# Strassen's seven products for three of eight weight halves in the down groups of two MLP quarters, and a later load of the last norm's weight

## The chip, the cores and the metric

One core of a Trainium2 chip runs one decoder layer as one program. The metric is the device time of that program in microseconds (us). PE is TensorE, DVE is VectorE, ACT is ScalarE, POOL is GpSimd, and SP issues nearly all the DMAs.

## What is computed

The layer has 256 tokens, a model width of 2048 and an MLP width of 8192, all in float32. Only the MLP is touched by the change:

```
h = rms_norm(x, norm2_g[l]) * (1.0 + sc2) + sh2
x = x + g2 * (jnp.square(jax.nn.relu(h @ w_mlp1[l])) @ w_mlp2[l])
...
return rms_norm(x, final_g)
```

`w_mlp1` is 2048 x 8192 and `w_mlp2` is 8192 x 2048. The gate `g2` is itself a row of 2048 numbers made from 16 blocks of a modulation matrix, and `final_g` is the weight of the last norm.

## The kernel before

**Two parts for each number.** A float32 operand is split into a high part of type f32r (a copy by ACT) and a low part (the rest, a subtraction by DVE). A product takes three matmuls: high by high, high by low, low by high. So each weight passes through ACT (`weight_hi`) and DVE (`weight_lo`) before PE uses it.

**Quarters, groups, halves.** The MLP is cut into four quarters of 2048 hidden features. A quarter has eight groups (`i` from 0 to 7): four *up* groups, each of which makes 512 of the quarter's hidden features for all tokens, and four *down* groups (`cg` = `i` - 4), each of which adds the quarter's share to 512 of the 2048 output columns. A group takes eight *halves* (`j`): a half is 256 rows of the weight by its 512 columns, lying in SBUF as two row tiles of 128 x 512. In an up group (`merged_rows`) a half is 16 matmuls, eight of 512 columns and eight of 256. In a down group (`token_rows`) a half is 12 matmuls of 512 columns: two row tiles, two token tiles of 128, three matmuls each, with the tokens' values as the stationary operand and the weights streaming past them. Each matmul has its own weight load (PEld).

**Buffers and order.** Weights arrive as blocks of 1 MB (two halves) in four buffers `raw`; SP loads the next block into a buffer when DVE has done both halves of the last one (`lo_done`). The parts of a half lie in one of four buffers, `w_hi[j % 4]` and `w_lo[j % 4]`, so ACT may start on half `j` only when PE has done half `j` - 4 (`pe_half`), and PE starts a half when `lo_done` has counted it. Every engine works through its list in program order. `mlp_quarter` is the list of ACT, and another of that name that of DVE: for each group and half it names what is done beside the weights: `copy_rest`, `up_sum`, `cast_up` and `up_rest` finish an up group (relu, square, split into `u_hi` and `u_lo`), `down_sum` adds a finished down group from PSUM to `y`, and `gate2_row` adds one block of the gate to `acc[0]`. The blocks of the gate come through the two buffers `mod_raw`.

**PSUM.** There are two halves of PSUM, `quad[0]` and `quad[1]`, of 2048 columns each. An up group fills one of them; a down group fills 1024 columns, `pair[cg]`, so two down groups share a `quad`. Quarter 0 is written out apart; quarters 1 and 2 run in a loop on PE and ACT; quarter 3 is followed by the gate, the residual and the last norm.

```
pe.wait_ge(u_ready, q * 4 + (j // 2 + 1))
pe.wait_ge(lo_done, g * 8 + (j + 1))
...
act.wait_ge(pe_half, g * 8 + j - 3)
...
if j == 4 and i >= 5 and not final:
    down_sum(q, i - 5)
...
if i < 4 and j == 3:
    gate2_row(q, i)
```

Of the kernel before, what the change touches and what calls it, by code (L numbers as in the profile page):

```python
# [7 lines left out]
P = 128  # L8
# [187 lines left out]

def relu_half(i):
    return 32 + 2 * i
# [10 lines left out]
def build(nc, x_d, c_d, wmod_d, bcol_d, bmod_d, n1_d, n2_d, fg_d, main_d, tail_d, bf_d, wck_d, wcv_d, pos_d,  # L209
# [3 lines left out]
    bias_scratch = nc.dram_tensor("bias_scratch", (NNSA, BPAD), f32, kind="Internal").ap()  # L213

    ctx = ExitStack()
    with ctx:
# [12 lines left out]
        mod_at = nc.sbuf_base - 16 * D  # L229
# [53 lines left out]
        def in_hold(name, start, shape, dt=f32):  # L283
# [69 lines left out]
                          for i, part in enumerate(("hi", "lo")))  # L353
        end_hi = [in_hold(f"end_hi{i}", 4 * K * i, [P, 2 * GW], f32r) for i in range(4)]
# [130 lines left out]
        acc_split = sem("acc_split")  # L485

        N_SMALL = 7

# [54 lines left out]
        def _(sp):  # L543
# [115 lines left out]
            sp.wait_ge(evac_dve, 4)  # L659
            sp.dma_start(acc[1][:, :], fg_d.to_broadcast([P, D])).then_inc(fg_in, 16)  # L660
            with sp.Fori(1, QUARTERS) as q:
                mlp_loads(q)
            for tt in range(TT):
# [9 lines left out]
        def _(pool):  # L673
# [40 lines left out]

            for s in range(2):
# [11 lines left out]
                pool.dma_start(a[0:1, :], bmod_d[s:s + 1, :]).then_inc(acc_init[s], 16)  # L727


        @block.scalar  # L730
        def _(act):
# [43 lines left out]
            def weight_hi(g, j, width=GW, end=False):  # L775
# [5 lines left out]
                A(dst[:, 0:2 * width], block_half(raw, j, width), ACT.Copy).then_inc(hi_done, 1)  # L781

# [267 lines left out]
            def mlp_quarter(q, final=False):  # L1050
                for i in range(8):
                    g = q * 8 + (G_MLP + i)
                    for j in range(HALVES):
# [3 lines left out]
                        if j == 6 and 1 <= i <= 4:  # L1057
                            cast_up(q, i - 1)
                        if final and (i, j) in ((6, 3), (6, 7)):
# [38 lines left out]
        def _(pe):  # L1098
# [25 lines left out]
            def token_rows(par, j, k, kk, a_hi, a_lo, begin, end, width=GW, tiles=range(TT), weights=None):  # L1124

                for tt in tiles:
# [5 lines left out]
                    mm(out, t_hi, hi, start=begin, stop=False)  # L1132
                    mm(out, t_hi, lo, start=False, stop=False)  # L1133
                    last = mm(out, t_lo, hi, start=False, stop=end)  # L1134
# [11 lines left out]
            def down_group(q, cg, gates=False):  # L1146

                g = q * 8 + (G_MLP + 4 + cg)
                for j in range(HALVES):
# [6 lines left out]
                    for kk in range(2):  # L1156
                        k = 2 * j + kk
                        last = token_rows(cg, j, k, kk, u_hi, u_lo, k == 0, k == KT - 1)
                    last.then_inc(pe_half, 1)
# [941 lines left out]

# [212 lines left out]
```

## Time and profile before

| | |
|---|---|
| device time, median of 3 runs | 1203.36 us (1203.27 to 1203.5) |
| the profiled execution's own time | 1203.75 us |
| its span, from the first to the last instruction | 1202.0 us |
| mean granted share of TensorE's clock | 0.982 |
| PE busy | 1153.5 us, 96% of the span |
| DVE busy | 898.1 us, 75% |
| ACT busy | 609.1 us, 51% |

The profiled execution's time is 1.75 us over its span, which is what lies around the program. A busy PE is one with a matmul in its pipeline: consecutive matmuls overlap in the records, so how fast it works is read from the distance of their starts, not from the length of one.

### The profile page before, as it was taken

To read this page: it belongs to the slowest core of one execution; us is meant where nothing else is said; L and a number is where in the kernel's file an instruction comes from. 1 tells how busy PE (TensorE), PEld (TensorE's weight loads), DVE (VectorE), ACT (ScalarE), POOL (GpSimd) and SP (SyncE) were. 2 spreads that over 40 slices of the span, in tenths; PEclk is the share of its full clock that TensorE was granted. 3 is DMA by queue.
4 is the path that set the end of the run, shared out by engine and by line. 5 is a ranking of instruction groups with operands and counts; after the bars stand their busy time and mean duration, and the time that the engine had idled before them with its cause. 6 is when DMAs were issued, how large, how long until landed. Compare 5 with 4: busy or idle time off the path is not lost.

```text
span 1202.0 us, 17358 instructions
## 1 busy us (share of the span) xinstructions
PE 1153.5 (96%) x6811; PEld 1004.2 (84%) x6811; DVE 898.1 (75%) x1025; ACT 609.1 (51%) x887; POOL 13.0 (1%) x31
## 2 busy tenths in 40 slices
PE   4998999989999998999999999999999999999996
PEld 4898988978887777999788888888888888888885
DVE  5998989999889988996766666545666545667674
ACT  6655447876754546444433444333444333445452
POOL 2000000000000000000000000000000000000000
PEclk7998999999989998999999999999999999999999
DMA  9999997547947797976666665456664556665441
GB/s 377 420 420 420 421 361 271 176 164 277 302 175 280 279 305 267 381 308 246 245 239 230 260 221 202 178 186 239 242 235 181 183 200 242 234 224 179 171 175 70
DMA packets 46872, 306.11 MB, mean 255 GB/s; under 512 B 6412, under 2 KB 8280, under 8 KB 10584
## 3 DMA queue, kind: packets, MB, share of 16 engines
q1 hardware_dynamic: 44304, 301.53, 66.8%
q10 hardware_dynamic: 1896, 2.64, 0.7%
q0 software_dynamic: 608, 1.07, 0.5%
q8 instruction: 43, 0.70, 0.2%
q14 instruction: 21, 0.17, 0.0%
HBM read 303.10 MB, written 2.12 MB: 254 GB/s over the span
## 4 chain that ended last, share of the span: by engine, by line
PE 71%; DVE 13%; ACT 6%; DMA 6%; issue 4%; SPq 0%; DVEq 0%; ACTq 0%
PE quad L1118 14%; PE quad L1132 12%; PE quad L1134 12%; PE quad L1133 12%; PE quad L1120 8%; PE quad L1108 4%; PE quad L1110 4%; PE quad L1109 4%; DMA mod_raw<-in_w_mod 3%; DVE w_lo L1610 3%; DMA first_raw<-in_w_mod 2%; DVE mod_raw L1617 2%; ACT w_hi L781 2%; ACT conv_p L821 2%; DVE conv_y L1717 1%
## 5 line engine op out<-in xcount | busy, mean ns | idle before, releaser
L1610 DVE TENSOR_TENSOR w_lo<-raw,w_hi 128x1024 fp32r<-128x1024 f32 (+1 forms) x372 | 446.2, 1207 | 249.5 <-ACT w_hi L781 248.7
L781 ACT ACTIVATE w_hi<-raw 128x1024 fp32r<-128x1024 f32 (+1 forms) x372 | 387.6, 1046 | 424.4 <-PE quad L1134 222.1
L1118 PE MATMUL quad<-act,w_hi 128*128 128x512 f32 x768 | 266.4, 390 | 0.0
L1108 PE MATMUL quad<-act,w_hi 128*128 128x256 f32 x760 | 216.1, 284 | 9.0 <-DVE w_lo L1610 6.9
L1120 PE MATMUL quad<-act,w_lo 128*128 128x256 f32 x768 | 216.6, 282 | 0.0
L1109 PE MATMUL quad<-act,w_hi 128*128 128x256 f32 x760 | 213.8, 281 | 0.0
L1110 PE MATMUL quad<-act,w_lo 128*128 128x256 f32 x760 | 213.7, 281 | 0.0
L1132 PE MATMUL quad<-w_hi,u_hi 128*128 128x512 f32 x496 | 196.3, 396 | 0.6 <-DVE u_lo L2074 0.6
L1134 PE MATMUL quad<-w_hi,u_lo 128*128 128x512 f32 x496 | 196.2, 396 | 0.0
L1133 PE MATMUL quad<-w_lo,u_hi 128*128 128x512 f32 x496 | 196.2, 395 | 0.0
L1118 PEld LDWEIGHTS quad<-act,w_hi 128*128 128x128 f32 x768 | 144.2, 188 | 30.3
L1108 PEld LDWEIGHTS quad<-act,w_hi 128*128 128x128 f32 x760 | 144.7, 190 | 12.0 <-issue 9.1
L1120 PEld LDWEIGHTS quad<-act,w_lo 128*128 128x128 f32 x768 | 145.1, 189 | 0.1
L1109 PEld LDWEIGHTS quad<-act,w_hi 128*128 128x128 f32 x760 | 144.7, 190 | 0.2
L1110 PEld LDWEIGHTS quad<-act,w_lo 128*128 128x128 f32 x760 | 144.5, 190 | 0.0
L1132 PEld LDWEIGHTS quad<-w_hi,u_hi 128*128 128x128 f32 x496 | 93.2, 188 | 23.5 <-DVE u_lo L2074 1.2
L1134 PEld LDWEIGHTS quad<-w_hi,u_lo 128*128 128x128 f32 x496 | 93.2, 188 | 22.6
L1133 PEld LDWEIGHTS quad<-w_lo,u_hi 128*128 128x128 f32 x496 | 93.2, 188 | 22.3
L1617 DVE CUSTOM_DVE_ANT_0 mod_raw<-mod_raw,acc 128x2048 f32<-128x2048 f32 x40 | 91.4, 2287 | 15.3 <-ACT acc L757 7.9
L1628 DVE SCALAR_TENSOR_TENSOR acc<-mod_raw,c_act,acc 128x2048 f32<-128x2048 f32 x32 | 75.0, 2345 | 0.0
L844 ACT ACTIVATE score<-score,neg_max 128x128 f32<-128x128 f32 x72 | 31.9, 444 | 53.9 <-DVE neg_max L1745 53.9
L821 ACT ACTIVATE conv_p<-conv_in,convw 128x256 f32<-128x256 f32 x108 | 45.9, 497 | 8.9 <-DVE conv_y L1717 8.9
(313 smaller groups left out, 1187.9 us busy)
## 6 DMA issues: line engine op xcount, KB each, us to landing
raw<-in_w_main SPq DMA_DIRECT2D x184, 1024.0 KB, 4.8
mod_raw<-in_w_mod SPq DMA_DIRECT2D x72, 1024.0 KB, 6.7
first_raw<-in_w_mod SPq DMA_DIRECT2D x14, 1024.0 KB, 14.6
late_raw<-in_w_mod SPq DMA_DIRECT2D x10, 1024.0 KB, 7.7
x_a<-in_x SPq DMA_DIRECT2D x2, 1024.0 KB, 6.9
bias_t<-bias_scratch ACTq DMA_DIRECT2D x1, 1536.0 KB, 16.2
raw<-in_w_tail SPq DMA_DIRECT2D x4, 352.0 KB, 8.5
x<-in_x SPq DMA_DIRECT2D x2, 512.0 KB, 7.8
```

The costliest lines, as they stand in the source:

```text
L781: A(dst[:, 0:2 * width], block_half(raw, j, width), ACT.Copy).then_inc(hi_done, 1)
L1108: mm(out, hi, act_hi[:, k, :], start=begin and m % 2 == 0, stop=False, skip_group_check=True)
L1109: mm(out, hi, act_lo[:, k, :], start=False, stop=False, skip_group_check=True)
L1110: last = mm(out, lo, act_hi[:, k, :], start=False, stop=end, skip_group_check=True)
L1118: mm(out, w_hi[j % 4][:, cols], act_both[:, k, :, :].rearrange("p h t -> p (h t)"), start=begin, stop=False, skip_group_check=True)
L1120: last = mm(out[:, 0:S], w_lo[j % 4][:, cols], act_hi[:, k, :], start=False, stop=end, skip_group_check=True)
L1132: mm(out, t_hi, hi, start=begin, stop=False)
L1133: mm(out, t_hi, lo, start=False, stop=False)
L1134: last = mm(out, t_lo, hi, start=False, stop=end)
L1610: TTn(lo[:, 0:2 * width], block_half(raw, j, width), hi[:, 0:2 * width].bitcast(f32), ALU.subtract)\
L1617: v.tensor_tensor_reduce(out=src[:, :], in0=src[:, :], in1=acc[0][:, :], scale=1.0, scalar=0.0, op0=ALU.mult, op1=ALU.add, accum_out=m_col ...
L1628: STT(out, src[:, :], c_act[:, bass.ds(k, 1)], out, ALU.mult, ALU.add).then_inc(mod_step, 1)
```

## The change

In the down groups of quarters 1 and 2, halves 1, 3 and 5 are computed in Winograd's form of Strassen's scheme. Such a half is a product of 256 tokens x 256 hidden features by 256 x 512 weights. Each matrix is cut into 2 x 2 blocks (tokens 128 x 128, weights 128 x 256). Seven products of sums of blocks take the place of eight. The sums of the hidden features (`token_sums`, then split in `sums_hi` and `sums_lo`) are made once for each of three up groups, those of the weights (`weight_sums`, split in `combined_hi` and in the second part of `split_lo`) for each such half. Three of the seven products go straight into the ordinary sums of the group (`plain`). The other four are of use to more than one block of the result and are added up apart (`mixed`); they are collected over both quarters in a buffer `shared` and added to `y` once, in quarter 3 (`shared_sums`, five instructions in the first three up groups).

With this go the following: a down group of these quarters fills a whole `quad` (1024 columns `plain`, 1024 `mixed`), and the two alternate; `split_sum` adds both parts; the sums of weights lie where `mod_raw` is, so the gate's blocks are loaded later in a group, the first two of a quarter behind a wait on PE; the sums of features lie in `acc[1]` and in `early_at`, so `final_g` is loaded into `acc[1]` in quarter 3; `shared` lies where `x2` (the residual) was, so `x2` is written to DRAM in quarter 0 and read back in quarter 3 (2 MB each way); POOL clears `shared`; the loop over quarters of SP and DVE is written out. The first two column blocks of the weights in such a half change places in the input.

```diff
+        shared = at("shared", 16 * K, [P, 4, 2 * GW])
+        t_sum, t_hi, t_lo = split_parts("t", [mod_at + 4 * D * i for i in range(2)], 2 * GW)
+        s_sum, s_hi, s_lo = split_parts("s", [early_at, acc_at, acc_at + 8 * GW], GW)
...
                         weights(q * 8 + (G_MLP + i), r)
-                        if i < 4 and r == 1:
+                        if q == QUARTERS - 1 and (i, r) == (3, 3):
+                            sp.wait_ge(shared_used, 1)
+                            sp.dma_start(x2[:, :, :].rearrange("p t n -> p (t n)"), x2_scratch[:, :])\
+                                .then_inc(x2_back, 16)
+                        if i < 4 and r == 3:
+                            if i < 2:
+                                sp.wait_ge(pe_half, half_end(q, -1, SPLIT_HALVES[-1]))
+                            if q == QUARTERS - 1 and i == 2:
+                                sp.dma_start(acc[1][:, :], fg_d.to_broadcast([P, D])).then_inc(fg_in, 16)
                             modulation(q * 4 + (5 * KT + i), i % 2)
...
+                if n == 20:
+                    sp.wait_ge(x2_sum, 4)
+                    sp.wait_ge(last_sum, 1)
+                    sp.dma_start(x2_scratch[:, :], x2[:, :, :].rearrange("p t n -> p (t n)")).then_inc(x2_saved, 16)
...
+                nc.gpsimd.memset(shared[:, :, :], 0.0).then_inc(shared_zero, 1)
...
+            def combined_hi(q, i, j):
+                n = split_of(i - 4, j)
+                act.wait_ge(t_made, q * 4 * N_SPLIT + (n + 1 - 4 * N_SPLIT))
+                A(t_hi[n % 2][:, :], t_sum[n % 2][:, :], ACT.Copy).then_inc(t_cast, 1)
...
+                        elif i >= 4 and j in SPLIT_HALVES and not final:
+                            split_hi(q, i, j)
+                            combined_hi(q, i, j)
...
+            def split_half(q, cg, j):
...
+                pe.wait_ge(s_split, q * N_SPLIT + (j // 2 + 1 - N_SPLIT))
+                product(mixed[0], a11, b11, first)
+                product(plain[0], a12, b21)
+                product(plain[1], s4, b22)
+                pe.wait_ge(t_done, q * 4 * N_SPLIT + (n + 1 - 4 * N_SPLIT))
+                product(mixed[1], s2, t2)
+                product(mixed[2], s1, t1, first)
+                product(mixed[3], s3, t3)
+                return product(plain[2], a22, t4)
...
-                        pe.wait_ge(evac_dve, q * 4 + (2 + 2 * par))
+                        pe.wait_ge(evac_dve, q * 4 + (3 + par))
...
-                    pe.wait_ge(up_used, q * 4 + (3 + cg // 2))
-                    down_group(q, cg)
+                    if cg < 2:
+                        pe.wait_ge(up_used, q * 4 + (3 + cg))
+                    else:
+                        pe.wait_ge(evac_dve, q * 4 + (4 + cg - 1))
+                    split_group(q, cg)
...
+            def split_sum(q, cg):
...
+                TTn(shared[:, cg, :], shared[:, cg, :], bank[:, 2 * GW:4 * GW], ALU.add).then_inc(shared_sum, 1)
+                TTn(y[:, :, cols], y[:, :, cols], bank[:, 0:2 * GW].rearrange("p (t n) -> p t n", t=TT), ALU.add)\
+                    .then_inc(evac_dve, 1)
...
+            def weight_sums(q, i, j):
+                n = split_of(i - 4, j)
+                g = q * 8 + (G_MLP + i)
+                dve.wait_ge(raw_full[j // 2], (g + 1) * 16)
+                if j < SPLIT_HALVES[2]:
+                    if i > 4:
+                        dve.wait_ge(pe_half, half_end(q, i - 1, j + 2))
+                else:
+                    dve.wait_ge(pe_half, half_end(q, i, SPLIT_HALVES[0]))
...
+                link(TTn(view(t_sum[n % 2][:, :], [[HW, 2], [1, HW]]), view(half, [[3 * HW, 2], [1, HW]]),
+                         view(half, [[-HW, 2], [1, HW]], HW), ALU.subtract))
+                link(TTn(t2, half[:, 3 * HW:4 * HW], t1, ALU.subtract))
+                TTn(t4, half[:, 2 * HW:3 * HW], t2, ALU.subtract).then_inc(t_made, 1)
...
+            def split_lo(q, i, j):
...
+                TTn(w_lo[j % 4][:, HW:4 * HW], block_half(raw, j, GW)[:, HW:4 * HW],
+                    w_hi[j % 4][:, HW:4 * HW].bitcast(f32), ALU.subtract).then_inc(lo_done, 1)
+                dve.wait_ge(t_cast, q * 4 * N_SPLIT + (n + 1 - 4 * N_SPLIT))
+                TTn(t_lo[n % 2][:, :], t_sum[n % 2][:, :], t_hi[n % 2][:, :].bitcast(f32), ALU.subtract).then_inc(t_done, 1)
...
                     for j in range(HALVES):
+                        split = not final and i >= 4 and j in SPLIT_HALVES
+                        if not final and i >= 4 and j + 1 in SPLIT_HALVES[0:2]:
+                            weight_sums(q, i, j + 1)
+                        if split and j == SPLIT_HALVES[2]:
+                            weight_sums(q, i, j)
+                        if final and (i, j) in ((0, 6), (1, 2), (1, 4), (2, 2), (2, 4)):
+                            next(sharing)
...
                         if j == 4 and i >= 5 and not final:
-                            down_sum(q, i - 5)
+                            split_sum(q, i - 5)
```

A low part `t_lo` is written over its sum `t_sum`, and there are two such pairs of buffers for the twelve split halves of a quarter; that is what the waits on `pe_half` in `weight_sums` guard.

**PE, half 1 of the first down group of a quarter, before.** `u_hi` and `u_lo` are the hidden features.

```order
L1155 REGISTER_ALU [waits u_ready]
L1132 MATMUL quad<-w_hi,u_hi 128x512 [waits lo_done]
L1133 MATMUL quad<-w_lo,u_hi 128x512
L1134 MATMUL quad<-w_hi,u_lo 128x512
L1132 MATMUL quad<-w_hi,u_hi 128x512
L1133 MATMUL quad<-w_lo,u_hi 128x512
L1134 MATMUL quad<-w_hi,u_lo 128x512
```

The same half with the change, up to its fourth product:

```order
L1263 ISA [waits lo_done]
L1259 MATMUL quad<-w_hi,u_hi 128x256 [waits s_split]
L1260 MATMUL quad<-w_lo,u_hi 128x256
L1261 MATMUL quad<-w_hi,u_lo 128x256
L1259 MATMUL quad<-w_hi,u_hi 128x256
L1260 MATMUL quad<-w_lo,u_hi 128x256
L1261 MATMUL quad<-w_hi,u_lo 128x256
L1259 MATMUL quad<-w_hi,s_hi_121 128x256
L1260 MATMUL quad<-w_lo,s_hi_121 128x256
L1261 MATMUL quad<-w_hi,s_lo_124 128x256
L1267 ISA
L1259 MATMUL quad<-t_hi_114,s_hi_121 128x256 [waits t_done]
```

Twelve matmuls of 512 columns have become 21 of 256, with a wait on `s_split` at the start and one on `t_done` after nine of them.

**DVE, from the first down group of a quarter into the second, before.** Every `w_lo` row is the low part of one half.

```order
L2089 TENSOR_TENSOR u_lo<-relu,u_hi 128x1024 [waits u_cast]
L1610 TENSOR_TENSOR w_lo<-raw,w_hi 128x1024 [waits hi_done] x6
L2100 TENSOR_TENSOR y<-y,quad 128x2x512 [waits evac_dve,pe_half]
L1610 TENSOR_TENSOR w_lo<-raw,w_hi 128x1024 [waits hi_done] x8
L2100 TENSOR_TENSOR y<-y,quad 128x2x512 [waits evac_dve,pe_half]
```

With the change, halves 2 to 5 of the second down group:

```order
L1739 TENSOR_TENSOR w_lo<-raw,w_hi 128x1024 [waits hi_done]
L2280 TENSOR_TENSOR w_lo<-raw,w_hi 128x768 [waits hi_done]
L2283 TENSOR_TENSOR t_lo_116<-t_sum_112,t_hi_114 128x1024 [waits t_cast]
L2238 TENSOR_TENSOR shared<-shared,quad 128x1024 [waits evac_dve,shared_zero,pe_half]
L2239 TENSOR_TENSOR y<-y,quad 128x2x512
L1739 TENSOR_TENSOR w_lo<-raw,w_hi 128x1024 [waits hi_done]
L2270 TENSOR_TENSOR t_sum_113<-raw 128x512 [waits pe_half,raw_full2]
L2272 TENSOR_TENSOR t_sum_113<-raw,t_sum_113 128x256 [waits dve_c]
L2273 TENSOR_TENSOR t_sum_113<-raw,t_sum_113 128x256 [waits dve_c]
L2280 TENSOR_TENSOR w_lo<-raw,w_hi 128x768 [waits hi_done]
L2283 TENSOR_TENSOR t_lo_117<-t_sum_113,t_hi_115 128x1024 [waits t_cast]
```

A split half has five instructions on DVE in place of one, the sum of a group two in place of one, and the sums of half 5 wait on PE (`pe_half`).

## Rows read from the trace of the kernel before

**Rows 1.** The page: span; busy time and share of engines; shares of the last chain.

```profile
span 1202.0 us, 17358 instructions
PE 1153.5 (96%) x6811; PEld 1004.2 (84%) x6811; DVE 898.1 (75%) x1025; ACT 609.1 (51%) x887; POOL 13.0 (1%) x31
PE 71%; DVE 13%; ACT 6%; DMA 6%; issue 4%; SPq 0%; DVEq 0%; ACTq 0%
```

**Rows 2.** Busy time by stretch: quarter 1's up and down groups, quarter 2's up groups.

```profile
core 0: us, PE busy (x) PEld busy (x) DVE busy (x) ACT busy (x) POOL busy (x), PEclk, DMA share, GB/s
655.91:744.66 88.75, 88.75 (x513) 78.67 (x512) 59.12 (x46) 39.57 (x38) 0.00 (x0) 1.00 0.61 224
744.66:834.26 89.60, 89.60 (x387) 72.14 (x385) 45.96 (x38) 35.79 (x34) 0.00 (x0) 1.00 0.55 201
834.26:923.02 88.76, 88.76 (x513) 78.67 (x512) 59.12 (x46) 39.57 (x38) 0.00 (x0) 1.00 0.61 224
```

**Rows 3.** Timeline of PE (start, length): first and thirteenth matmul of a down group.

```profile
744.66 0.40 PE L1132 MATMUL quad<-w_hi,u_hi 128*128 128x512 f32 x1
...
747.46 0.40 PE L1132 MATMUL quad<-w_hi,u_hi 128*128 128x512 f32 x1
```

**Rows 4.** Timeline of PE, quarter 0: matmuls of 256 columns, 24 starts apart.

```profile
535.38 0.28 PE L1108 MATMUL quad<-act,w_hi 128*128 128x256 f32 x1
...
538.17 0.28 PE L1108 MATMUL quad<-act,w_hi 128*128 128x256 f32 x1
```

**Rows 5.** Timeline of the weight loads in the same stretch.

```profile
540.04 0.19 PEld L1110 LDWEIGHTS quad<-act,w_lo 128*128 128x128 f32 x1
540.16 0.19 PEld L1108 LDWEIGHTS quad<-act,w_hi 128*128 128x128 f32 x1
```

**Rows 6.** All waits, 655.91 to 1012.62: us in total, times, longest us.

```profile
DVE w_lo L1610 <- ACT w_hi L781: 146.3, 102, 1.7
ACT w_hi L781 <- PE quad L1134: 105.9, 62, 1.8
ACT w_hi L781 <- PE quad L1120: 88.8, 58, 1.8
ACT u_hi L1033 <- DVE relu L2083: 11.3, 8, 1.6
```

**Rows 7.** Timeline of DVE: 1024 wide; the second needs the first.

```profile
684.00 1.21 DVE L2081 TENSOR_TENSOR relu<-relu,quad 128x1024 f32<-128x1024 f32 x1
685.24 1.23 DVE L2083 SCALAR_TENSOR_TENSOR relu<-relu 128x1024 f32<-128x1024 f32 x1
686.38 1.22 DVE L1610 TENSOR_TENSOR w_lo<-raw,w_hi 128x1024 fp32r<-128x1024 f32 x1
```

**Rows 8.** Timeline of DVE: 512 wide, then 2048 wide, with what follows each.

```profile
544.79 0.68 DVE L1698 TENSOR_TENSOR act<-h_f,act 128x512 fp32r<-128x512 f32 x1
545.39 1.22 DVE L1610 TENSOR_TENSOR w_lo<-raw,w_hi 128x1024 fp32r<-128x1024 f32 x1
...
836.75 2.35 DVE L1628 SCALAR_TENSOR_TENSOR acc<-mod_raw,c_act,acc 128x2048 f32<-128x2048 f32 x1
839.01 1.21 DVE L2100 TENSOR_TENSOR y<-y,quad 128x1024 f32<-128x1024 f32 x1
```

**Rows 9.** Timeline of ACT and DVE: both parts of a down group's half 7.

```profile
756.06 1.06 ACT L781 ACTIVATE w_hi<-raw 128x1024 fp32r<-128x1024 f32 x1 [1.65 <-PE quad L1134]
...
757.15 1.22 DVE L1610 TENSOR_TENSOR w_lo<-raw,w_hi 128x1024 fp32r<-128x1024 f32 x1 [1.29 <-ACT w_hi L781]
```

**Rows 10.** The page: DMA issues, size of one, median us from issue to landing.

```profile
raw<-in_w_main SPq DMA_DIRECT2D x184, 1024.0 KB, 4.8
mod_raw<-in_w_mod SPq DMA_DIRECT2D x72, 1024.0 KB, 6.7
```

**Rows 11.** Groups of POOL: the largest memset.

```profile
L725 POOL MEMSET acc<- 128x2048 f32 x2 | 3.6, 1802 | 100.9 <-DVE m_col L1617 100.9
```

More of the change, by code:

```diff
@@ L727, in _ @@
                 pool.dma_start(a[0:1, :], bmod_d[s:s + 1, :]).then_inc(acc_init[s], 16)
+                if s:
+                    shared_zeros()
         @block.scalar
@@ L1131, in token_rows @@
                     t_hi, t_lo = a_hi[:, k, tt * P:(tt + 1) * P], a_lo[:, k, tt * P:(tt + 1) * P]
-                    mm(out, t_hi, hi, start=begin, stop=False)
-                    mm(out, t_hi, lo, start=False, stop=False)
-                    last = mm(out, t_lo, hi, start=False, stop=end)
+                    mm(out, t_hi, hi, start=begin, stop=False, skip_group_check=True)
+                    mm(out, t_hi, lo, start=False, stop=False, skip_group_check=True)
+                    last = mm(out, t_lo, hi, start=False, stop=end, skip_group_check=True)
                 return last
@@ new lines, in split_group @@
+            def split_group(q, cg):
+                g = q * 8 + (G_MLP + 4 + cg)
+                for j in range(HALVES):
+                    pe.wait_ge(u_ready, q * 4 + (j // 2 + 1))
+                    pe.wait_ge(lo_done, g * 8 + (j + 1))
+                    if j in SPLIT_HALVES:
+                        last = split_half(q, cg, j)
+                    else:
+                        for kk in range(2):
+                            k = 2 * j + kk
+                            last = token_rows(2 * (cg % 2), j, k, kk, u_hi, u_lo, k == 0, k == KT - 1)
@@ new lines, in token_sums @@
+            def token_sums(q, i):
+                dve.wait_ge(up_square, q * 4 + (i - 3))
+                r4 = relu[:, :].rearrange("p (k t) -> p k t", k=4)
+                a11, a21, a12, a22 = (r4[:, 2 + k, tt * P:(tt + 1) * P] for k, tt in ((0, 0), (0, 1), (1, 0), (1, 1)))
+                s1, s3, s2, s4 = (s_sum[i][:, m * P:(m + 1) * P] for m in range(4))
+                link(TTn(s1, a21, a22, ALU.add))
+                TTn(s3, a11, a21, ALU.subtract)
+                link(TTn(s2, s1, a11, ALU.subtract))
+                TTn(s4, a12, s2, ALU.subtract).then_inc(s_made, 1)
@@ new lines, in shared_sums @@
+            def shared_sums():
+                parts = shared[:, :, :].rearrange("p g (m n) -> p g m n", m=4)
+                m1, m6, m5, m7 = (parts[:, :, m, :] for m in range(4))
+                y4 = y[:, :, :].rearrange("p t (g n) -> p t g n", g=4)
+                dve.wait_ge(shared_sum, 4 * len(SPLIT_QUARTERS))
+                dve.wait_ge(evac_dve, 4 * QUARTERS)
+                link(TTn(m6, m6, m1, ALU.add))
+                yield
+                link(TTn(m7, m7, m6, ALU.add))
+                yield
+                link(TTn(y4[:, 0, :, :], y4[:, 0, :, :], shared[:, :, 0:GW], ALU.add))
+                yield
+                y5 = y4.rearrange("p t g (h n) -> p t g h n", h=2)
+                link(TTn(y5[:, 1, :, :, :], y5[:, 1, :, :, :], view(shared[:, :, :], [[2 * GW, 4], [0, 2], [1, HW]], 3 * HW),
+                         ALU.add))
+                yield
+                last = y5[:, :, :, 1, :]
+                TTn(last, last, view(shared[:, :, :], [[0, TT], [2 * GW, 4], [1, HW]], 2 * HW), ALU.add)\
+                    .then_inc(shared_used, 1)
+                dve.wait_ge(shared_used, 1)
+                yield
@@ L2146, in mlp_quarter @@
                             weight_lo(N_GROUPS - 1, END_ORDER[j], last=j)
+                        elif split:
+                            split_lo(q, i, j)
                         else:
```

104 lines of the change are left out of this document (95 added, 9 removed).

## The prediction

> **What bounds the kernel now.** I read the page first: PE is busy for 96% of the span and holds 71% of the chain that ended last [rows 1]. That is a mean over very different stages, so next comes the table by stretch for the quarters that the change touches [rows 2]: there PE is busy for the whole of every stretch, at a granted clock of 1.00 (the 2.4 GHz level), while DVE is busy for 59.1 of 88.75 us in the up groups and 46.0 of 89.6 in the down groups, and ACT for 39.6 and 35.8. Third, the list of waits of these 357 us [rows 6]: it has four rows, and PE waits in none of them. DVE waits for ACT's high parts and ACT waits for PE, which frees one of four buffers per half. So the stretch is as long as PE's list of matmuls, and DVE and ACT have to be looked at only for whether they stay ahead.
>
> A busy PE can still work at different speeds, so the price of a matmul is read from distances of starts. In a down group twelve matmuls of 512 columns, one half, take 747.46 - 744.66 = 2.80 us [rows 3]; 32 such halves make the 89.60 of the stretch. Where matmuls have 256 columns, 24 of them take 538.17 - 535.38, 2.80 us to the rounding [rows 4]: 0.1167 us each, half the price of a 512 one.
>
> How far ahead the other two are: ACT begins half 7 of that down group at 756.06, right after PE has done half 3 (744.66 + 4 x 2.80 = 755.86), and DVE is done with it at 758.37 [rows 9]. PE starts it at 744.66 + 7 x 2.80 = 764.26. The lead is 5.9 us.
>
> **PE's part.** There are 2 quarters x 4 down groups x 3 halves = 24 split halves. Each has 21 matmuls of 256 columns (7 products, 3 matmuls each) in place of 12 of 512: 21 x 0.1167 = 2.45 for 2.80 us, 0.35 less. 24 x 0.35 = **8.4 us**. Each split half also has two more waits on PE (on `s_split` and `t_done`). From below they cost nothing: both stretches of [rows 3, 4] run over the boundary of a half, with its waits, without a longer distance. From above, each lets PE's pipe run dry for one weight load, 0.19 us [rows 5]: 48 x 0.19 = 9.1, the whole gain. I take nothing, since the boundary is the same kind of wait in the same list.
>
> Nine more weight loads per split half are hidden as well: in the stretch of 256 columns each matmul has a load of its own, the loads last 0.19 us and begin 0.12 apart [rows 5], and still the matmuls start 0.117 apart. The Trainium skill speaks against that: the page "TensorE: Matmul & The Clock Gate", section "The mechanism", says that a weight load overlaps with matmuls in flight only if it goes to another row group of the array. Here all loads fill all 128 rows, and this case's trace disagrees with it. By that rule a split half would pay for 21 loads where it paid for 12, and the change would lose; by the rows it gains the 8.4.
>
> **DVE's part.** What it pays for one instruction, from start to next start: 1024 wide 1.14 us, 1.24 if the next one needs its result [rows 7]; 512 wide 0.60 and 2048 wide 2.26 [rows 8]. A line through these gives 0.33 for 256 wide and 0.87 for 768, and 0.10 more where the next one needs it. `weight_sums` is then 0.70 + 0.43 + 0.33 = 1.46, `split_lo` 0.87 + 1.14 = 2.01: a split half costs DVE 3.47 us in place of 1.14. A down group from the second on: 5 x 1.14 + 3 x 3.47 + 2 x 1.14 (`split_sum`) = 18.4 us. The first has no `split_sum` but `up_sum` (1.24 + 1.14) and `up_rest` (1.14): 19.6. PE takes 5 x 2.80 + 3 x 2.45 = 21.35 for a group. So DVE is hidden with 1.8 to 3 us to spare per group, where before it had some 12. No row has the new shapes. From below their price is the above; from above, each of 256 wide costs as much as a 512 one that is waited for (0.70): 20.3 and 21.5, still about PE's time. I take the line, since the sum into `relu`, which reads PSUM with a stride, costs as much as the plain 1024 ones [rows 7].
>
> ACT has 768 and 1024 columns in place of 1024 in a split half. Even at 1.06 for each [rows 9] that is 11 x 1.06 = 11.7 of 21.35.
>
> **The tightest place** is half 5 of a quarter's first down group, since its sums may only be written once PE has done half 1, and `up_sum`, the low part of half 5 and `up_rest` stand behind them in DVE's list. From the start of the group: PE has done half 1 at 2.80 + 2.45 = 5.25; the low part of half 4, ahead in the list, is done at about 2.80 + 1.06 + 1.22 = 5.1. Sums to 6.7, `up_sum` to 9.1, low part of half 5 to 10.0, `t_lo` to 11.2, `up_rest` to 12.3, low part of half 6 to 13.5. PE wants half 5 at 3 x 2.80 + 2 x 2.45 = 13.3, its `t_lo` nine matmuls later at 14.35, and half 6 at 15.75. The smallest margin is 2.2 us.
>
> **The rest, at nothing, with its cover.** In three up groups `token_sums` and `sums_lo` are four instructions of 128 and one of 512 columns, at most 4 x 0.70 + 0.60 = 3.4 us on top of 59.1 / 4 = 14.8 of 22.2. In quarter 3 `shared_sums` is 2 x 1.24 + 3 x 2.36 = 9.6 us over three up groups; where it comes thickest (third group, halves 2 to 5: four low parts, two of these sums, the gate's block, `up_sum`: 13.9 us, while PE runs 4 x 2.77 = 11.1) it uses 2.8 of the 5.9 us of lead.
>
> SP: a block of the gate is loaded when DVE has done the group before, right behind a block of weights, and lands 6.7 us later [rows 10]; DVE wants it after four more halves, 11.1 us. For the first of a quarter SP waits until PE has done half 5 of the last group, 2.9 us after DVE has done that group (PE needs 5.25 from the end of half 3, ACT and DVE 2.4), which leaves 1.5. Behind it in SP's queue stands the next block of weights, which waits for DVE's second half, later than that anyway. In quarter 3 the 2 MB of `x2` come ahead of the fourth block: 6.7 + 2 x 1.9 (6.7 - 4.8 for each further MB) = 10.5 at the least, 6.7 + 2 x 4.8 = 16.3 at the most, against 11.1. In the worst case DVE is 5.2 late and the lead is used up: 1 to 2 us once. I take nothing, nearer to the pair that was seen. The write of `x2` pushes a block of weights back by at most 2 x 4.8, to 14.4 after its issue; ACT wants it six halves after, at 16.6. POOL's memset, 4096 wide, is 2 x 1.8 = 3.6 us [rows 11] and is waited for a quarter later. `final_g` is wanted in the sixth group of quarter 3. Cover gone, `final_g` would be one load of 4.8 us.
>
> **The sum.** 1203.75 (profiled) - 8.4 = 1195.35; that run was 0.39 over the median of 1203.36, so the median should be **1195.0 us**, 0.7% less.
>
> **The rivals.**
> - *PE waits in half 5.* The chain above is late by more than its 2.2 us, from waits between DVE, ACT and PE that I have counted too low. Against it: each link in [rows 7, 9] takes 0.04 us at most beyond the work. A wait of x per group gives 1195.0 + 8x: 1199.0 at 0.5.
> - *PE's pipe runs dry at the new waits.* With half the upper price, 48 x 0.095 = 4.6: 1199.6; with all of it 1204.1, no change. Against it stands the boundary in [rows 4].
> - *DVE becomes the bound (slower).* Place: the down groups of quarters 1 and 2, where 12.7 of its 18.4 us are new work. PE waits once a group costs DVE over 21.35, and the change loses once it costs more than the 22.4 of before, that is if the new work costs 16.7, 1.31 times its price. At 1.5 times a group is 24.75: 8 x 2.35 = 18.8 more, 1222. For it: views in two pieces, one of them walked backwards, an operand in PSUM, sums written in place. Against it: the price in [rows 7].
> - *The weight loads come to show (slower).* If each matmul of a split half had to wait for its own load, 21 x 0.19 = 3.99 in place of 2.80: 24 x 1.19 = 28.6 more, 1232. It is the skill's rule in "The mechanism" as this kernel would meet it; [rows 4, 5] speak against it.
>
> **How the numbers follow.** Forecast 0.78 (own range 1194.0 to 1196.5), wait in half 5 0.07, dry pipe 0.06, DVE the bound 0.06, loads 0.03. The range 1193.8 to 1199.6 holds the forecast, a wait of up to half a microsecond per group and the lower half of the dry pipe, some 0.87. What a measurement of this kernel can tell from no change is about 0.2%, 2.4 us. Faster by more than that: 0.78 + 0.06 + 0.03 = 0.87; slower: the last two and a tail of the others, 0.09; between: 0.04.
>
> **What would show it.** Right: in quarters 1 and 2 the down stretch is 4 x 21.35 = 85.4 us long, PE busy throughout; matmuls of a split half start 0.117 apart, also across `t_done`; DVE is busy for some 75 us of such a stretch, with ACT or PE still ending its waits; the up groups keep 88.75. Wrong: a row in which PE waits for `t_lo`, `u_lo` or `w_lo`; a larger distance inside a split half; DVE without idle time; or, in quarter 3, PE waiting for `w_lo` behind the gate's fourth block.

## The result and the profile after

The changed kernel takes **1195.15 us**, median of 4 runs (1193.96 to 1195.41); the kernel before took 1203.43 on the same chip (4 runs). The ratio is 0.9928, 95% interval 0.9916 to 0.994. The forecast was 1195.0, faster. The profiled execution took 1195.41, with a span of 1193.7. Of the runs told of below one, of e8_four_halves, took 2476.64 us; its kernel's ratio is that of the other five runs.

The page of the changed kernel: span, busy time, shares of the last chain.

```profile
span 1193.7 us, 17736 instructions
PE 1143.4 (96%) x7027; PEld 1007.7 (84%) x7027; DVE 978.6 (82%) x1164; ACT 629.9 (53%) x917; POOL 16.6 (1%) x32
PE 70%; DVE 13%; ACT 6%; DMA 6%; issue 4%; SPq 0%; DVEq 0%; ACTq 0%
```

Beside [rows 1], DVE has 80 us more work and PE 10 us less. The shares of the chain hardly move, so the page alone does not say where the time came from. Busy time by stretch does (quarter 1's up and down groups, then quarter 2's):

```profile
core 0: us, PE busy (x) PEld busy (x) DVE busy (x) ACT busy (x) POOL busy (x), PEclk, DMA share, GB/s
655.05:743.80 88.75, 88.75 (x514) 78.67 (x513) 66.69 (x68) 42.20 (x42) 0.00 (x0) 1.00 0.62 228
743.80:829.62 85.82, 85.82 (x494) 74.92 (x493) 73.25 (x83) 43.89 (x45) 0.00 (x0) 1.00 0.57 205
829.62:918.37 88.75, 88.75 (x514) 78.67 (x512) 67.82 (x69) 42.20 (x42) 0.00 (x0) 1.00 0.61 227
918.37:1004.19 85.82, 85.82 (x494) 74.93 (x493) 73.26 (x83) 43.91 (x45) 0.00 (x0) 1.00 0.58 205
```

The up groups keep their 88.75 to the hundredth, with 8 us more DVE work in them. A down stretch has gone from 89.60 [rows 2] to 85.82: 2 x 3.78 = **7.56 us**. PE is still busy throughout at a granted clock of 1.00, and DVE's busy time has risen from 46.0 to 73.3 with 12.6 us left idle. The waits of these two quarters (us in total, times, longest us):

```profile
ACT w_hi L840 <- PE quad L1202: 75.1, 48, 1.8
DVE w_lo L1739 <- ACT w_hi L840: 52.4, 40, 1.6
ACT w_hi L840 <- PE quad L1216: 31.3, 24, 1.8
ACT w_hi L847 <- PE quad L1261: 19.9, 14, 1.4
ACT t_hi L853 <- DVE t_sum L2273: 13.4, 8, 1.9
...
DVE t_lo L2283 <- ACT t_hi L853: 1.5, 6, 0.3
...
DVE t_sum L2270 <- PE quad L1261: 0.5, 2, 0.2
```

As in [rows 6], no row has PE as the one that waits. The last row is the guard on half 5's sums: DVE waited there twice, a quarter of a microsecond each time. The row above it, DVE waiting for `t_hi`, comes once in each group but the first.

Now a split half on PE (start, length): its first matmul, the three around the wait on `t_done`, and the first one of the next half.

```profile
746.59 0.28 PE L1259 MATMUL quad<-w_hi,u_hi 128*128 128x256 f32 x1
...
747.54 0.28 PE L1261 MATMUL quad<-w_hi,s_lo 128*128 128x256 f32 x1
747.66 0.28 PE L1259 MATMUL quad<-t_hi,s_hi 128*128 128x256 f32 x1
747.78 0.28 PE L1260 MATMUL quad<-t_lo,s_hi 128*128 128x256 f32 x1
...
749.08 0.40 PE L1214 MATMUL quad<-w_hi,u_hi 128*128 128x512 f32 x1
```

The wait on `t_done` stands between 747.54 and 747.66, a distance like the others. The 21 matmuls take 749.08 - 746.59 = 2.49 us. The stretch gives it more finely: 85.82 less 20 halves of 2.80 leaves 29.82 for twelve split ones, 2.485 us each and 0.1183 for a matmul, where the prediction had 0.1167. The saving is 0.315 us per half, and twelve of them are the stretch's 3.78.

The tight place, half 5 of the first down group (the group begins at 743.80), on DVE:

```profile
749.36 0.69 DVE L2270 TENSOR_TENSOR t_sum<-raw 128x512 f32<-128x512 f32 x1 [0.24 <-PE quad L1261]
750.08 0.42 DVE L2272 TENSOR_TENSOR t_sum<-raw,t_sum 128x256 f32<-128x256 f32 x1
750.54 0.42 DVE L2273 TENSOR_TENSOR t_sum<-raw,t_sum 128x256 f32<-128x256 f32 x1
750.89 1.21 DVE L2210 TENSOR_TENSOR relu<-relu,quad 128x1024 f32<-128x1024 f32 x1
752.13 1.23 DVE L2212 SCALAR_TENSOR_TENSOR relu<-relu 128x1024 f32<-128x1024 f32 x1
753.28 0.95 DVE L2280 TENSOR_TENSOR w_lo<-raw,w_hi 128x768 fp32r<-128x768 f32 x1
754.14 1.22 DVE L2283 TENSOR_TENSOR t_lo<-t_sum,t_hi 128x1024 fp32r<-128x1024 f32 x1
755.28 1.22 DVE L2218 TENSOR_TENSOR u_lo<-relu,u_hi 128x1024 fp32r<-128x1024 f32 x1
756.41 2.36 DVE L1739 TENSOR_TENSOR w_lo<-raw,w_hi 128x1024 fp32r<-128x1024 f32 x2
```

The sums cost 750.89 - 749.36 = 1.53 us (priced at 1.46), the two low parts 755.28 - 753.28 = 2.00 (2.01). From the group's start the sums are done at 7.1, `w_lo` of half 5 at 10.4, `t_lo` at 11.6, the low part of half 6 at about 13.8: each 0.3 to 0.4 later than in the prediction's chain, most of it because the sums begin at 5.56 where 5.25 was put. PE wants half 6 at 15.86, so the margin was 2.0 us where 2.2 was forecast.

DVE's longest wait for a DMA in quarter 3 is the one for the gate's fourth block, which lands behind the 2 MB of `x2`:

```profile
1076.62 2.35 DVE L1757 SCALAR_TENSOR_TENSOR acc<-mod_raw,c_act,acc 128x2048 f32<-128x2048 f32 x1 [3.29 <-DMA mod_raw<-in_w_mod]
```

It is 3.3 us late, between the prediction's bounds of -0.6 and 5.2, and inside the 5.9 us of lead [rows 9]: no wait of PE follows.

### The profile page after: what moved, and what is told of

It reads as the page before. It is cut to its first block, busy times and chain, and to the rows that moved or that the text cites. A ratio compares the mean times of both kernels' runs of the same rounds, so it can differ in the third digit from the quotient of the medians.

```text
span 1193.7 us, 17736 instructions
## 1 busy us (share of the span) xinstructions
PE 1143.4 (96%) x7027; PEld 1007.7 (84%) x7027; DVE 978.6 (82%) x1164; ACT 629.9 (53%) x917; POOL 16.6 (1%) x32
## 4 chain that ended last, share of the span: by engine, by line
PE 70%; DVE 13%; ACT 6%; DMA 6%; issue 4%; SPq 0%; DVEq 0%; ACTq 0%
PE quad L1200 15%; PE quad L1214 10%; PE quad L1215 10%; PE quad L1216 10%; PE quad L1202 8%; PE quad L1190 4%; PE quad L1192 4%; PE quad L1191 4%; DMA mod_raw<-in_w_mod 3%; DVE w_lo L1739 3%; DMA first_raw<-in_w_mod 2%; DVE mod_raw L1746 2%; PE quad L1260 2%; PE quad L1259 2%; PE quad L1261 2%
## 5 line engine op out<-in xcount | busy, mean ns | idle before, releaser
L840 ACT ACTIVATE w_hi<-raw 128x1024 fp32r<-128x1024 f32 (+1 forms) x348 | 361.2, 1044 | 333.7 <-PE quad L1216 146.5
L1739 DVE TENSOR_TENSOR w_lo<-raw,w_hi 128x1024 fp32r<-128x1024 f32 (+1 forms) x348 | 416.0, 1205 | 142.4 <-ACT w_hi L840 141.0
L1214 PE MATMUL quad<-w_hi,u_hi 128*128 128x512 f32 x400 | 158.3, 396 | 0.6 <-DVE u_lo L2203 0.6
L1216 PE MATMUL quad<-w_hi,u_lo 128*128 128x512 f32 x400 | 158.2, 396 | 0.0
L1215 PE MATMUL quad<-w_lo,u_hi 128*128 128x512 f32 x400 | 158.2, 396 | 0.0
L1216 PEld LDWEIGHTS quad<-w_hi,u_lo 128*128 128x128 f32 x400 | 75.1, 188 | 18.1
L1214 PEld LDWEIGHTS quad<-w_hi,u_hi 128*128 128x128 f32 x400 | 75.1, 188 | 18.1 <-DVE u_lo L2203 1.2
L1215 PEld LDWEIGHTS quad<-w_lo,u_hi 128*128 128x128 f32 x400 | 75.2, 188 | 16.9
```

Source lines behind the costliest of these rows:

```text
L1214: mm(out, t_hi, hi, start=begin, stop=False, skip_group_check=True)
L1215: mm(out, t_hi, lo, start=False, stop=False, skip_group_check=True)
L1216: last = mm(out, t_lo, hi, start=False, stop=end, skip_group_check=True)
L1739: TTn(lo[:, 0:2 * width], block_half(raw, j, width), hi[:, 0:2 * width].bitcast(f32), ALU.subtract)\
```

## The experiments

**My theory.** All of the gain is the split halves' matmuls, priced by their distance of starts. The new waits, the weight loads and DVE's work are hidden, and the other edits are worth nothing. **The rivals.** The rest of the change gives or takes something; the longer distance (0.1183) is the cost of the new waits, of the operands or of the loop that they stand in; DVE is close to becoming the bound. "Down" is the length of quarter 1's and quarter 2's down stretch in the profiled execution.

| kernel | median us (runs) | before | ratio, 95% interval | down |
|---|---|---|---|---|
| the change | 1195.15 (4) | 1203.43 | 0.9928 [0.9916, 0.994] | 85.82, 85.82 |
| e1_no_split_half | 1203.36 (11) | 1203.32 | 0.9997 [0.9988, 1.0006] | 89.59, 89.59 |
| e2_one_quarter | 1199.75 (6) | 1203.32 | 0.997 [0.9957, 0.9982] | 85.83, 89.59 |
| e3_narrow | 1204.28 (10) | 1203.32 | 1.0009 [0.9999, 1.0018] | 90.08, 90.08 |
| e4_one_wait | 1196.31 (4) | 1203.32 | 0.9943 [0.9927, 0.9958] | 85.83, 85.82 |
| e5_order | 1195.36 (4) | 1203.43 | 0.9929 [0.9914, 0.9943] | 85.83, 85.82 |
| e6_dve_one_more | 1195.72 (4) | 1203.43 | 0.9935 [0.992, 0.9949] | 85.82, 85.83 |
| e7_dve_three_more | 1242.63 (4) | 1203.43 | 1.0317 [1.03, 1.0334] | 108.95, 108.98 |
| e8_four_halves | 1196.42 (6) | 1203.43 | 0.9935 [0.9922, 0.9948] | 86.20, 86.19 |
| e9_four_but_first | 1193.06 (6) | 1203.65 | 0.9913 [0.9897, 0.9929] | 84.89, 84.88 |
| e10_weights_stationary | 1203.7 (1) | 1203.65 | one run | 89.60, 89.59 |
| e11_change_again | 1195.76 (5) | 1203.32 | 0.9937 [0.9923, 0.995] | 85.82, 85.82 |
| e12_thirty_again | 1193.7 (5) | 1203.32 | 0.9921 [0.9907, 0.9934] | 84.89, 84.89 |

### All but the split halves: e1_no_split_half

```diff
-                    if j in SPLIT_HALVES:
-                        last = split_half(q, cg, j)
-                    else:
-                        for kk in range(2):
+                    for kk in range(2):
...
-                TTn(shared[:, cg, :], shared[:, cg, :], bank[:, 2 * GW:4 * GW], ALU.add).then_inc(shared_sum, 1)
+                TTn(shared[:, cg, :], shared[:, cg, :], shared[:, cg, :], ALU.add).then_inc(shared_sum, 1)
```

The high, low and combined parts of these halves go too. Kept are the memset, the way of `x2` out and back, the later gate, the second sum of a group, `final_g`'s new place.

> All of the change but the split halves: the 24 halves are ordinary ones of 12 matmuls of 512 columns again; the way of x2 through DRAM, the later loads of the gate's blocks and of final_g, the alternating halves of PSUM, the sums of hidden features, split_sum and shared_sums (over zeros) stay. Theory (the gain is PE's shorter list and nothing else; the rest is hidden): the median of before, 1203.4 us, within 0.5, and down stretches of 89.6 us. Rival (something else in the change gives or costs time): over 0.8 us off 1203.4; if the split halves really brought the forecast 8.4 and the rest cost some of it, 1203.8 or more.

Measured: 1203.36 against 1203.32, with down stretches of 89.59. The interval leaves the rest of the change no more than about a tenth of a per cent either way (-1.4 to 0.7 us). The gain is the split halves'.

### The split halves in one quarter: e2_one_quarter

```diff
-                    if j in SPLIT_HALVES:
+                    if j in SPLIT_HALVES and q in ONE_QUARTER:
...
-            with pe.Fori(1, QUARTERS - 1) as q:
+            for q in SPLIT_QUARTERS:
```

`ONE_QUARTER` is (1,); ACT's list is written out in the same way, so waits are on constants there and on PE.

> Split halves in quarter 1 alone, 12 in place of 24; PE's and ACT's lists of the two quarters written out. Theory (each split half is worth the same): half of the gain, 1203.4 - 4.1 = 1199.3 us, with one down stretch of 85.8 us and one of 89.6. Rival (PE's distance in split halves is longer than 0.1167 us because PE runs them in a loop with register instructions): the one stretch is 85.4 us with the lists written out.

Measured: 1199.75, 3.57 below before; the split quarter's down stretch is 85.83 and the other's 89.59. The gain is in proportion to the quarters, and the distance inside a split half stays 0.118 with the lists written out: the loop and its registers are not what makes it longer.

### Narrow matmuls without the sums: e3_narrow and e10_weights_stationary

Both kernels drop the split halves and run the same three halves of a group as 24 matmuls of 256 columns, in the two possible roles. In e3_narrow the token columns are loaded into the array and the weights stream through, as in the change:

```diff
+                        mm(out, t_hi, hi, start=False, stop=False, skip_group_check=True)
+                        mm(out, t_hi, lo, start=False, stop=False, skip_group_check=True)
+                        last = mm(out, t_lo, hi, start=False, stop=False, skip_group_check=True)
```

In e10_weights_stationary the weights are loaded and the token columns stream, as in [rows 4]:

```diff
+                    mm(out, hi, u_hi[:, k, :], start=False, stop=False, skip_group_check=True)
+                    mm(out, hi, u_lo[:, k, :], start=False, stop=False, skip_group_check=True)
+                    last = mm(out, lo, u_hi[:, k, :], start=False, stop=False, skip_group_check=True)
```

> As the kernel without split halves, but halves 1, 3 and 5 are computed in 24 matmuls of 256 columns in place of 12 of 512, with the same operands and results. It asks why a matmul of a split half took 0.1183 us and not 0.1167. Theory (it lies with narrow matmuls that have tokens as the stationary operand): 24 x 0.1183 = 2.84 us per half, a down stretch of 90.1 us, 1204.3 in all. Rival (it lies with the operands of the seven products, the sums): 2.80 us, 89.6, 1203.4. Both: nothing is lost to the twelve further weight loads.

> As the kernel with narrow matmuls in halves 1, 3 and 5, but the operands change roles: the weights are loaded and the hidden features of both token tiles stream past them, 24 matmuls of 256 columns. The sums of these halves then belong to the transposed product, so this run is only for its distances. Theory (the longer distance lies with the role: tokens loaded, weights streaming): 0.1167 us, a down stretch of 89.6. Rival (it lies with where in SBUF these operands are, or with the place in the program): 0.1185, 90.1, as before.

PE in e3_narrow, first matmul of a narrow half and of the next half:

```profile
746.54 0.28 PE L1247 MATMUL quad<-w_hi,u_hi 128*128 128x256 f32 x1
...
749.38 0.40 PE L1211 MATMUL quad<-w_hi,u_hi 128*128 128x512 f32 x1
```

The same in e10_weights_stationary (the operand that streams is named first):

```profile
747.29 0.28 PE L1245 MATMUL quad<-u_hi,w_hi 128*128 128x256 f32 x1
...
750.09 0.40 PE L1211 MATMUL quad<-w_hi,u_hi 128*128 128x512 f32 x1
```

24 matmuls take 2.84 us in the one role, 0.1183 each, and 2.80 in the other, 0.1167 each. The stretches say the same: 90.08 against 89.59, which is 0.49 for 12 halves, 0.0017 for a matmul. So the longer distance comes neither from Strassen's sums nor from their waits: these matmuls pay it without either, and no longer pay it when the operands change roles. With the roles, what streams changes as well: `w_hi` and `w_lo`, buffers that ACT and DVE fill anew for each half, or `u_hi` and `u_lo`, which lie ready. These runs do not tell the two apart, and the cause stays open. Nor does the role alone set the price: in the up groups, where the weights are loaded too, a matmul of 512 columns and one of 256 take 88.75 / 256 = 0.3467 us together, less than the 0.2333 + 0.1167 of the rows above.

### One wait fewer in the middle, another order: e4_one_wait and e5_order

In e4_one_wait PE waits on `t_done` at the start of the split half and not after nine matmuls:

```diff
                 pe.wait_ge(s_split, q * N_SPLIT + (j // 2 + 1 - N_SPLIT))
+                pe.wait_ge(t_done, q * 4 * N_SPLIT + (n + 1 - 4 * N_SPLIT))
...
-                pe.wait_ge(t_done, q * 4 * N_SPLIT + (n + 1 - 4 * N_SPLIT))
```

> The wait on t_done stands at the start of a split half, ahead of the first product, in place of after the third. Theory (its arrival has 3 us to spare, and the wait itself costs nothing): 1195.2 us, as with the change, and distances of 0.118 us. Rival (the wait in the middle makes the longer distance): 2.45 us per split half and 1194.3.

Measured: down stretches of 85.83 and 85.82, the change's to the hundredth. A wait in the middle of the half costs PE nothing. The median, 1196.31, lies within the spread that the change's own runs show (1193.96 to 1196.65 with e11_change_again).

In e5_order the three matmuls of a product run as hi by hi, lo by hi, hi by lo:

```diff
-                    mm(out, a[0], b[1], start=False, stop=False, skip_group_check=True)
-                    return mm(out, a[1], b[0], start=False, stop=last, skip_group_check=True)
+                    mm(out, a[1], b[0], start=False, stop=False, skip_group_check=True)
+                    return mm(out, a[0], b[1], start=False, stop=last, skip_group_check=True)
```

> The three matmuls of a product stand in another order: high by high, low by high, high by low (stationary by streaming), so that two neighbours stream the same operand and the stationary one changes each time. It asks what makes a narrow matmul with tokens as the stationary operand take 0.118 to 0.1185 us where one with weights in that place takes 0.1167. Theory (it lies with loading the same stationary operand twice in a row while the streaming one changes): 0.1167 us, a down stretch of 85.4 us, 1194.3. Rival (it lies with where the operands are kept, not with their order): 0.118, 85.8, 1195.2.

Measured: 85.83 and 85.82 again. The idea that the distance depends on which operand repeats from one matmul to the next has fallen.

### More work for DVE: e6_dve_one_more and e7_dve_three_more

The 768-wide low part of a split half is made once or three times more, each one waited for:

```diff
+                for _ in range(1):
+                    link(TTn(w_lo[j % 4][:, HW:4 * HW], block_half(raw, j, GW)[:, HW:4 * HW],
+                             w_hi[j % 4][:, HW:4 * HW].bitcast(f32), ALU.subtract))
```

(In e7_dve_three_more it is `range(3)`.)

> The low part of a split half's weights (768 wide, 0.87 us, with a wait of 0.1) is made twice: 3 x 0.97 = 2.9 us more of DVE's work in each down group. Theory (PE's list bounds the stretch, DVE had 3 us to spare per group): a group costs DVE 21.3 us, PE 21.45, the first one 22.5, which the lead of 5.9 us covers: 1195.2 us, down stretches of 85.8. Rival (DVE is already what PE waits for, behind the records): 2.9 x 8 = 23 us more, 1218.

> The same low part is made four times: 8.7 us more of DVE's work in each down group, 27.1 us and 28.3 in the first, against PE's 21.45. Theory (the change loses once a group costs DVE more than 22.4 us): DVE is the bound, a down stretch is 28.3 + 3 x 27.1 = 109.6 us less the lead of 5.9, about 104, and the program 36 us slower than with the change: 1231, between 1225 and 1237. Rival (the price of DVE's instructions overlaps more than their starts tell): under 1215.

With one more, 2.9 us a group, DVE is busy for 82.72 of 85.82 us and the stretch does not move:

```profile
746.35:832.17 85.82, 85.82 (x494) 74.94 (x493) 82.72 (x95) 43.94 (x45) 0.00 (x0) 1.00 0.54 198
```

With three more, 8.7 us a group, the stretch takes 108.95. The waits of PE in e7_dve_three_more, 655 to 1050:

```profile
PEld quad L1259 <- DVE w_lo L2283: 31.8, 14, 4.1
PE quad L1259 <- DVE w_lo L2283: 25.8, 14, 3.7
...
PEld quad L1214 <- DVE w_lo L1739: 12.3, 10, 1.9
...
PE quad L1214 <- DVE w_lo L1739: 10.2, 6, 1.7
```

So DVE does become the bound, as the rival has it, and now it alone sets the length: by the prediction's prices it has 19.6 + 3 x 18.4 + 4 x 8.7 = 109.6 us to do, and the stretch is 108.95. The size I expected (1231) was 12 us short, since I let the 5.9 us of lead [rows 9] absorb part of each stretch. Most of that lead is there again at the end of a stretch: in e7_dve_three_more the low part of the first half is done at 741.02, 5.0 us before PE starts that half (745.98), and that of the first half behind the stretch at 851.16, 3.8 us before PE starts it (854.93). Only the 1.2 us between them can shorten the stretch.

### A fourth split half: e8_four_halves and e9_four_but_first

Half 7 is split as well, in each group, with a fourth set of token sums in space that is free by then; its weight sums wait until PE has done half 3:

```diff
-SPLIT_HALVES = (1, 3, 5)
+SPLIT_HALVES = (1, 3, 5, 7)
...
-                    dve.wait_ge(pe_half, half_end(q, i, SPLIT_HALVES[0]))
+                    dve.wait_ge(pe_half, half_end(q, i, j - 4))
```

In e9_four_but_first this is left out in the first down group of a quarter alone:

```diff
+SPLITS = [(cg, j) for cg in range(4) for j in SPLIT_HALVES if (cg, j) != (0, 7)]
```

> A fourth split half, 7, in the same groups; the sums of the third split half's kind wait likewise, and the fourth set of sums of hidden features lies in tiles that are dead by then. Theory (PE's list bounds the stretch): PE takes 4 x 2.80 + 4 x 2.485 = 21.1 us for a group; DVE 4 x 1.14 + 4 x 3.47 + 2.28 = 20.7, in the first group 23.6; the lead covers that: 84.6 us per down stretch, 2.5 us less in all, 1192.7. Rival (DVE, with its waits for ACT's parts, has become the bound): a group over 21.1 on DVE, PE waits for t_lo or w_lo, and the time is 1194 to 1200.

> Half 7 is split too, but not in the first down group of a quarter, where up_sum and up_rest stand in DVE's list: 30 split halves in place of 24. Theory (a split half pays as long as DVE's list of a group is shorter than PE's): first group 21.45 us on PE and 21.2 on DVE, the others 21.14 and 20.7 to 21.1: down stretches of 21.45 + 3 x 21.14 = 84.9 us in place of 85.8, PE waits for nothing, 1.9 us less than with the change, 1193.3. Rival (DVE's waits for ACT's casts make its list longer than PE's, as in the kernel with four in all groups): PE waits, 85.5 to 86.2 us, 1195 or more.

e8_four_halves, its first down stretch, and the waits of PE in both quarters:

```profile
744.49:830.69 86.20, 85.40 (x530) 76.08 (x529) 81.78 (x104) 46.23 (x50) 0.00 (x0) 1.00 0.53 184
```

```profile
PEld quad L1221 <- DVE w_lo L1746: 2.8, 6, 0.6
PE quad L1221 <- DVE w_lo L1746: 1.6, 6, 0.4
```

e9_four_but_first, both down stretches:

```profile
742.20:827.09 84.89, 84.89 (x522) 75.64 (x520) 80.54 (x100) 46.10 (x49) 0.00 (x0) 1.00 0.55 193
...
915.85:1000.73 84.88, 84.88 (x521) 75.66 (x520) 80.52 (x100) 46.07 (x49) 0.00 (x0) 1.00 0.55 192
```

Four split halves in each group should take 16 x 2.49 + 16 x 2.80 = 84.6 us; e8_four_halves takes 86.2, since PE now waits for low parts of DVE. It is the rival's wait, and it eats the gain of the additional halves. PE waits three times in a stretch, at the first half of the second, third and fourth group:

```profile
766.22 0.50 PE L1221 MATMUL quad<-w_hi,u_hi 128*128 128x512 f32 x1 [0.42 <-DVE w_lo L1746]
...
787.83 0.50 PE L1221 MATMUL quad<-w_hi,u_hi 128*128 128x512 f32 x1 [0.20 <-DVE w_lo L1746]
...
809.43 0.50 PE L1221 MATMUL quad<-w_hi,u_hi 128*128 128x512 f32 x1 [0.18 <-DVE w_lo L1746]
```

These starts are 21.61 and 21.60 us apart, where PE's own list of a group takes 21.14. So a group with four split halves costs DVE 21.6 us, not the 20.7 that I expected, and the second and third group, which have neither `up_sum` nor `up_rest`, make PE wait too. Most of the difference is what my price left out: the sums take 1.53 and not 1.46, and DVE waits 0.26 for ACT's `t_hi` in two halves of each of the last three groups (both quarters together):

```profile
DVE t_lo L2290 <- ACT t_hi L860: 3.1, 12, 0.3
```

With the first group left at three, PE waits for nothing: 15 x 2.485 + 17 x 2.80 = 84.9, as measured. But DVE's list has not become shorter than PE's in the other groups. The low part of the first half of the second, third and fourth group in e9_four_but_first, and PE's start of that half:

```profile
760.26 1.22 DVE L1754 TENSOR_TENSOR w_lo<-raw,w_hi 128x1024 fp32r<-128x1024 f32 x1
763.66 0.40 PE L1229 MATMUL quad<-w_hi,u_hi 128*128 128x512 f32 x1
...
781.87 1.22 DVE L1754 TENSOR_TENSOR w_lo<-raw,w_hi 128x1024 fp32r<-128x1024 f32 x1
784.80 0.40 PE L1229 MATMUL quad<-w_hi,u_hi 128*128 128x512 f32 x1
...
803.54 1.22 DVE L1754 TENSOR_TENSOR w_lo<-raw,w_hi 128x1024 fp32r<-128x1024 f32 x1
805.94 0.40 PE L1229 MATMUL quad<-w_hi,u_hi 128*128 128x512 f32 x1
```

DVE's starts are 21.61 and 21.67 apart, PE's 21.14, and the lead of a finished low part goes from 2.2 us to 1.7 to 1.2. So the time came out as expected, but not for the expected reason: a first group with three split halves leaves DVE a lead, and the other three use up half a microsecond of it each. In e8_four_halves the first group has used all of it. DVE's busy time in the stretch does not show this: in e6_dve_one_more it was higher (82.72 for 81.78) and PE did not wait, since a group there costs DVE 21.3 us by the prices against 21.46 on PE.

This version has the lowest median of all. Run again beside the change on one chip:

> The change as it is, beside the kernel with 30 split halves on one chip, since the two were timed on different ones: 1195.2 us, 8.2 under before.

> The kernel with 30 split halves again. Theory (each of the six further split halves takes 0.315 us from PE's list): 1.9 us under the change, 1193.3, with down stretches of 84.9 us. Rival (what it gains there is given back elsewhere): within 0.8 us of the change.

1195.76 and 1193.7, 2.06 us apart, where the stretches give 2 x 0.93 = 1.9. The intervals of the two ratios overlap; the stretches are the same to the hundredth in both profiled executions of either kernel.

## Why the prediction was right

- **The bound.** PE's list of matmuls sets the length of a down stretch before and after; all of the gain that can be placed, 7.56 us, lies in the two stretches named, and without the split halves (e1_no_split_half) it is gone. The medians differ by 8.28 in the first comparison and by 7.56 in the repeated one. The remainder of the first stands ahead of quarter 1's up groups, which begin at 655.05 in place of 655.91; runs of the kernel before by themselves spread over more than that (1201.3 to 1206.2). That 1195.15 lies as near as 0.15 us to the forecast is therefore in part luck: the forecast gave the split halves 0.8 us too much, and the first comparison shows 0.7 us more than they gave.
- **The term that was mis-sized.** The price of a matmul of 256 columns: 0.1167 forecast, 0.1183 measured, so a split half takes 2.485 and not 2.45, and 24 of them save 7.6 and not 8.4 us; a stretch is 85.82, not 85.4. [rows 4] were taken from a stretch where the weights are loaded and the features stream, and the split halves have it the other way round. e3_narrow and e10_weights_stationary show the same difference when the two operands change places and nothing else. A larger distance inside a split half was one of the prediction's signs of being wrong; it came, but not from the waits or the weight loads that the rivals had in mind.
- **The waits on `s_split` and `t_done`** cost nothing, as taken: the timeline has no longer distance at them, and moving one (e4_one_wait) changes nothing.
- **The weight loads** are hidden: all loads here fill the 128 rows, last 0.19 us [rows 5], and the matmuls start 0.118 apart. The Trainium skill, page "TensorE: Matmul & The Clock Gate", section "The mechanism", says in its list that a load overlaps with matmuls in flight only if it goes to another row group. The trace disagrees with that. Ahead of that list the same section of the Trainium skill names a second case, a load into a background weight buffer, which the prediction left out; with it the trace would agree, but no run shows which buffer a load fills.
- **DVE's price and its room** held: sums 1.53 for 1.46, low parts 2.00 for 2.01, 73.3 us busy for 75, 2.0 us of margin for 2.2. The point at which DVE decides was put at 21.35 us of work in a group; at 18.4 + 2.9 = 21.3 (e6_dve_one_more) it still costs nothing, at 21.6 (e8_four_halves) PE waits in each further group, at 27.1 (e7_dve_three_more) the excess is paid nearly in full.
- **The rivals.** A wait of PE in half 5 did not come, nor did the pipe run dry. DVE as the bound was right as a mechanism and not reached: it takes effect with a fourth split half in every group, one step beyond the change. The 12.7 us that this rival calls new work are all of a group but five ordinary low parts; by the same prices the change adds 18.4 - 9 x 1.14 = 8.1 us to a group.
- **The edits at nothing** were worth nothing; the one risk named, the gate's fourth block, was 3.3 us late and was taken up by the lead.

## What to carry to other kernels

Where one engine is busy throughout a stretch, price a change by distances of starts of that engine's instructions, and take them from a row with the same operand in the same role: the same width in the other role was 1.5% off, a tenth of this gain. Trading matmuls for additions pays as long as the adding engine's work in one group, its waits for other engines included, stays below the matmuls' time in that group. Past that point it pays only while the adding engine's lead lasts, so look at how much lead each group uses up; leaving the group that has other work besides as it is can keep enough for the rest. A lead of one engine over another delays the first wait; where the slower engine is the bound it shortens a stretch only by what is gone of it at the end.

## What the runs showed of the hardware that was not expected

- The distance of 256-column matmuls changes when the operands change roles: 0.1183 us with the tokens loaded and the weights streaming, 0.1167 the other way round (e3_narrow, e10_weights_stationary). Order within a product (e5_order) and the place of a wait (e4_one_wait) do not change it. Whether it is the role or the buffers that stream is open.
- A gap can cost PE its clock. In e7_dve_three_more PE starts no matmul between 759.12 and 763.17, and then runs at a granted clock of 0.57, with 256-column matmuls 0.214 apart from 763.64 to 766.85 (the 1.2 GHz level) in place of 0.118: 15 x 0.096 = 1.4 us lost. Quarter 2 shows the same: no start between 956.83 and 960.88, and distances of 0.214 from 961.77 to 964.97. After the gap from 789.06 to 791.77 in the first stretch the distances are 0.118 from the second matmul on, but for one of 0.19 behind the wait on `t_done`. Busy time by stretch, in and behind the long gap and behind the short one:

```profile
759.00:763.20 4.20, 0.55 (x4) 0.11 (x2) 4.10 (x6) 3.90 (x4) 0.00 (x0) 1.00 0.00 0
763.20:767.20 4.00, 4.00 (x21) 4.00 (x22) 4.00 (x4) 0.00 (x0) 0.00 (x0) 0.57 0.73 260
...
791.70:796.00 4.30, 4.23 (x28) 3.96 (x29) 4.26 (x6) 0.94 (x2) 0.00 (x0) 1.00 0.63 244
```

The first of these rows also shows why the clock column must be read beside the busy column: its 1.00 stands for a stretch in which PE worked for 0.55 of 4.20 us.
